# A two-layer transformer block: feed-forward by product, sums in 256-column matmuls, and new orders for norms and banks

## What was changed

Gate/up tiles are computed product by product, 256 columns each, into the first half of their two banks; the copy-out of the cross part and its addition go away, VectorE reads the banks directly, and ScalarE's SiLU comes ahead of the splits. Each 512-column matmul of `sum_unit` becomes two of 256. Diagonals of the norm's factors are made on ScalarE, and the mix row's matmuls move into the unit `xr1`. Banks of two jobs are shifted, a merge bank is freed one operation earlier, and `ki`/`qi0`, `o_lo` and merge steps change their places.

```diff
     def job(self, name, bank=None):
         if bank is None:
             bank = self.turn = (self.turn + 1) % 4
+            if name in (("bc1", 1), ("pt", 15)):
+                bank = (bank + (1 if name[0] == "bc1" else 3)) % 4
...
 # GpSimd: power()
-                if diagonal:
+                if n == 4:
                     g.drain()
-                    e = g.tensor_scalar(diag[:, tt, :], ident[:], rstd[:, tt:tt + 1], None, ALU.mult)
...
 # ScalarE: ffn()
-                gated(0)
+                diagonals(l, 10 if st == "ffn2" else 0, True)
                 a.wait_ge(row_done, 2 * l + (st == "ffn2") + 1)
                 a.activation(rstd_row[:], acc2(0)[:, 0, :], ACT.Copy).then_inc(row_ready, 1)
+                silu(0)
                 nxt(0, 0)
-                silu(0)
                 nxt(0, 1)
...
+            def diagonals(l, first, scaled=False):
+                for tt in range(TT):
+                    a.wait_ge(rstd_ready, l * 12 + first + tt + 1)
+                    a.activation(diag[:, tt, :], ident[:], ACT.Copy, scale=rstd[:, tt:tt + 1]).then_inc(diag_ready, 1)
+                    if scaled:
+                        a.activation(scaled_rstd[:, tt:tt + 1], rstd[:, tt:tt + 1], ACT.Copy, scale=0.5)
...
+                copy_out(l, "qi0", qi[:, 0:2, :])
                 splits(a, split_hi, l, "misc")
-                copy_out(l, "qi0", qi[:, 0:2, :])
...
 # VectorE: ffn(), filler(), the stream of slots
-                    v.tensor_tensor(gu_s[:, c, 0, :], gu_s[:, c, 0, :], rstd_row[:], ALU.mult).then_inc(gate_ready, 1)
+                    v.tensor_tensor(g_s[:, c, :], work[:, 2 * c, 0:SEQ], rstd_row[:], ALU.mult)\
+                     .then_inc(bank_free[2 * c], 1)
...
-                    v.tensor_tensor(h_f[:, c, :], h_s[:, c, :], gu_s[:, c, 1, :], ALU.mult).then_inc(h_f_ready, 1)
+                    v.tensor_tensor(h_f[:, c, :], h_s[:, c, :], work[:, 2 * c + 1, 0:SEQ], ALU.mult)\
+                     .then_inc(bank_free[2 * c + 1], 1)
...
                         v.scalar_tensor_tensor(out=g2, in0=g2, scalar=1.0, in1=ps2((name, half)), op0=ALU.add,
-                                               op1=ALU.mult)
+                                               op1=ALU.mult).then_inc(bank_of((name, half)), 1)
                         v.drain()
-                        e = v.tensor_tensor(m2, m2, g2, ALU.add)
-                        e.then_inc(bank_of((name, half)), 1)
+                        v.tensor_tensor(m2, m2, g2, ALU.add).then_inc(gate_added, 1)
...
+                    filler(l, FILL[s], (0,))
                     splits(v, split_lo, l, ahead, (1,))
-                    if s == 0:
+                    if s == 4:
                         v.wait_ge(oa_ready, l * 1 + 1)
...
-                    filler(l, FILL[s])
+                    if s != 6:
+                        filler(l, FILL[s], (1,))
...
 # TensorE: sum_unit(), gate_up(), the mix row
-                        mm = pe.matmul(acc[:, tt, nh * 512:nh * 512 + 512], xx[:, k0 + kk, tt * P:tt * P + P],
-                                       ww[:, slot, kk * D + nh * 512:kk * D + nh * 512 + 512],
...
+                        for c in (512 * nh, 512 * nh + 256):
+                            mm = pe.matmul(acc[:, tt, c:c + 256], xx[:, k0 + kk, tt * P:tt * P + P],
+                                           ww[:, slot, kk * D + c:kk * D + c + 256],
...
-                            pe.matmul(work[:, 2 * c + g, :], w_hi[:, slot, at_w:at_w + P], act[:, :, k, :],
-                                      start=(k == 0), stop=False, skip_group_check=True)
...
-                            mm = pe.matmul(work[:, 2 * c + g, 0:SEQ], w_lo[:, slot, at_w:at_w + P], act_hi[:, k, :],
...
+                    for n, k in products(KT, at == 0):
+                        if n == 1 and k == KT // 2 and middle:
                             middle()
+                        operands_ready(l, u, n, k, KT, order if at == 0 else None)
+                        xx, ww = ((act_hi, w_hi), (act_hi, w_lo), (act_lo, w_hi))[n]
                         for g in range(2):
                             at_w = k * 256 + g * P
+                            mm = pe.matmul(work[:, 2 * c + g, 0:SEQ], ww[:, slot, at_w:at_w + P], xx[:, k, :],
...
-                two_tiles(l, "xr1", x_hi=raw_hi, x_lo=raw_lo)
+                two_tiles(l, "xr1", x_hi=raw_hi, x_lo=raw_lo, middle=mix_row)
```

More of the change, by code:

```diff
@@ L335, in block_kernel @@
         v_b = at("v_b", [P, TT, BW], over="kc")
-        gu_s = at("gu_s", [P, 2, 2, SEQ], over="k_b")
+        g_s = at("g_s", [P, 2, SEQ], over="k_b")
         mem_pt = (pt, at("mem_pt", [P, 2, 2, 2, P], over="k_b"))
@@ L404, in block_kernel @@
         ssq_ready = sem("ssq_ready")
-        mix_diag = sem("mix_diag")
+        diag_ready = sem("diag_ready")
         rstd_ready = sem("rstd_ready")
@@ L409, in block_kernel @@
         nt_scaled = sem("nt_scaled")
-        cross_ready = sem("cross_ready")
         row_done = sem("row_done")
         row_ready = sem("row_ready")
-        gate_ready = sem("gate_ready")
         silu_ready = sem("silu_ready")
-        h_f_ready = sem("h_f_ready")
         h_hi_ready = sem("h_hi_ready")
@@ L459, in block_kernel @@
         gained = sem("gained")
+        gate_added = sem("gate_added")
         out_ready = [sem(f"out_ready{nh}") for nh in range(2)]
@@ L574, in wait_tile, with wait_gate @@
             eng.wait_ge(job_done, l * JOBS + i * 4 + (PLAN.jobs[(st, no, 1)] + 1))
+        def wait_gate(eng, l, st, no, i=0):
+            eng.wait_ge(job_done, l * JOBS + i * 4 + (PLAN.jobs[(st, no, 0)] + 1))
         def wait_tile_bank(eng, l, st, no, g, more, i=0):
@@ L730, in _, with power @@
             g.drain().then_inc(consts_ready, 1)
-            def power(l, n, tt, diagonal=True):
+            def power(l, n, tt):
                 step = (SUMS_OF + SUMS_OF[:1])[n] // TT
@@ L740, in power @@
                 e = g.tensor_tensor(rstd[:, tt:tt + 1], ms[:, tt:tt + 1], minus_half[:, 0:1], ALU.pow)
-                if diagonal:
+                if n == 4:
                     g.drain()
-                    e = g.tensor_scalar(diag[:, tt, :], ident[:], rstd[:, tt:tt + 1], None, ALU.mult)
-                    if n in (0, 4, 5, 6):
-                        e = g.tensor_scalar(scaled_rstd[:, tt:tt + 1], rstd[:, tt:tt + 1],
-                                            float(P) ** -0.5 if n == 4 else 0.5, None, ALU.mult)
+                    e = g.tensor_scalar(scaled_rstd[:, tt:tt + 1], rstd[:, tt:tt + 1], float(P) ** -0.5, None, ALU.mult)
                 e.then_inc(rstd_ready, 1)
@@ L789, in _ @@
                     for tt in range(TT):
-                        power(l, n, tt, False)
+                        power(l, n, tt)
                 for s in range(STREAM):
@@ L805, in _ @@
                         for tt in range(TT):
-                            power(l, 3, tt, False)
+                            power(l, 3, tt)
                 for n in range(4, len(SUMS_OF) + 1):
                     for tt in range(TT):
-                        power(l, n, tt, l + 1 < DEPTH or n < len(SUMS_OF))
+                        power(l, n, tt)
         @block.scalar
@@ L846, in ffn @@
             def ffn(l, st):
[L847 to L851, removed]
                 def silu(no, i=0):
                     c = no % 2
-                    a.wait_ge(gate_ready, l * (2 * FT) + i * 2 + (tile_no(st, no) + 1))
-                    a.activation(h_s[:, c, :], gu_s[:, c, 0, :], ACT.Silu).then_inc(silu_ready, 1)
+                    wait_tile_bank(a, l, st, no, 0, 2, i)
+                    a.activation(h_s[:, c, :], g_s[:, c, :], ACT.Silu).then_inc(silu_ready, 1)
                 def h_high(no, i=0, dst=h_hi):
                     c = no % 2
-                    a.wait_ge(h_f_ready, l * (2 * FT) + i * 2 + (tile_no(st, no) + 1))
+                    wait_tile_bank(a, l, st, no, 1, 2, i)
                     a.activation(dst[:, c, :], h_f[:, c, :], ACT.Copy).then_inc(h_hi_ready, 1)
@@ L874, in tile @@
                     no = FFN_ORDER[at][1]
-                    gated(no, i)
+                    silu(no, i)
                     nxt(at, 0, i)
-                    silu(no, i)
                     nxt(at, 1, i)
@@ L903, in ffn @@
                 tile(at)
-                gated(FT - 2)
+                silu(FT - 2)
                 nxt(at + 1, 0)
-                silu(FT - 2)
                 nxt(at + 1, 1)
@@ L910, in ffn @@
                 h_high(FT - 2, dst=last_hi)
-                gated(FT - 1)
                 silu(FT - 1)
@@ L921, in filler @@
                 if kind[0] == "g" and kind != "gr":
[L922 to L925, removed]
+                    merge = "b" + kind[1] + "0" if j >= 2 else {"ga": None, "gc": "ba1", "gb": "bc1"}[kind]
+                    if merge in ("ba0", "ba1"):
+                        wait_evac(a, l, (merge, j % 2))
+                    elif merge:
```

(66 more changed lines are left out.)

## What the kernel has to compute

```python
def swiglu_ffn(h, w_gu, w_down):                      # w_gu 1024 x 5632, w_down 2816 x 1024
    g, u = jnp.split(h @ w_gu, 2, axis=-1)
    return (jax.nn.silu(g) * u) @ w_down

for l in range(DEPTH):
    x = x + 0.5 * swiglu_ffn(rms_norm(x, ffn1_norm[l]), ffn1_w_gu[l], ffn1_w_down[l])
    h = rms_norm(x, mix_norm[l])
    (x_r, g_r, q_b, c_kv, q_i, k_i, w_i, q_c, k_c, v_c, f_c, gate_a, gate_b, gate_c) = split(h @ w_in[l])
    ...
    merged = (sigmoid(gate_a) * (o_a @ w_branch[l, 0]) + sigmoid(gate_b) * (o_b @ w_branch[l, 1])
              + sigmoid(gate_c) * (o_c @ w_branch[l, 2]))
    x = x + merged @ w_out[l]
    x = x + memory_cross_attention(rms_norm(x, xattn_norm[l]), rms_norm(mem, mem_norm[l]), ...)
    x = x + 0.5 * swiglu_ffn(rms_norm(x, ffn2_norm[l]), ffn2_w_gu[l], ffn2_w_down[l])
return rms_norm(x, final_norm)
```

## Baseline

| what | value |
|---|---|
| median of 3 runs | 1,368.35 us (1,368.22 to 1,369.7) |
| profiled execution: its time, its span | 1,370.65 us, 1,368.5 us |
| TensorE busy | 1,345.3 us (98%) |
| VectorE busy | 948.7 us (69%) |
| ScalarE busy | 785.7 us (57%) |
| GpSimd busy | 149.7 us (11%) |
| mean granted TensorE clock | 0.999 |
| DMA | 243.38 MB, mean 178 GB/s |

### Its profile

The page is one execution under the profiler, slowest core; times in us unless marked ns, Lnnn a source line. Parts: engine busy times, 40 slices in busy tenths (PEclk is TensorE's granted clock), DMA queues, the critical chain, the costliest instruction groups (busy, mean ns, idle before and its releaser), DMA issues.

```text
span 1368.5 us, 23717 instructions
## 1 busy us (share of the span) xinstructions
PE 1345.3 (98%) x8805; PEld 1206.0 (88%) x8805; DVE 948.7 (69%) x1460; ACT 785.7 (57%) x1389; POOL 149.7 (11%) x188
## 2 busy tenths in 40 slices
PE   8999999999999999999999999999999999999997
PEld 7888889999999988888888888899989989888886
DVE  6666678887756657666676666789777656666665
ACT  6555566755754565555565555676556446655554
POOL 4010010022410210000010000100234002100000
PEclk9999999999999999999999999999999999999999
DMA  8777656645445447666566667565454555476661
GB/s 251 212 193 213 195 167 180 193 149 184 150 158 187 154 124 217 189 197 192 169 190 197 184 184 210 149 187 183 144 182 138 164 176 163 145 207 192 184 187 75
DMA packets 286384, 243.38 MB, mean 178 GB/s; under 512 B 14344, under 2 KB 263608, under 8 KB 286304
## 3 DMA queue, kind: packets, MB, share of 16 engines
q1 hardware_dynamic: 284176, 236.77, 57.0%
q10 hardware_dynamic: 1600, 4.25, 0.9%
q0 software_dynamic: 528, 1.26, 0.6%
HBM read 241.18 MB, written 1.27 MB: 177 GB/s over the span
## 4 chain that ended last, share of the span: by engine, by line
issue 65%; PE 22%; DVE 4%; POOL 3%; ACT 3%; POOLq 2%; DVEq 1%; DMA 1%; ACTq 0%
PE work L1653 14%; PE work L1725 2%; DVE w_lo L540 1%; POOLq L739 1%; PE acc L1682 1%; PE work L1729 1%; POOL diag L743 1%; ACT w_hi L532 1%; PE acc L1881 1%; PE work L1904 1%; PE work L1892 1%; POOLq L742 1%; DMA rows_dram<-brow_dram 0%; DVEq L1418 0%; PE work L1666 0%
## 5 line engine op out<-in xcount | busy, mean ns | idle before, releaser
L540 DVE TENSOR_TENSOR w_lo<-raw,w_hi 128x1024 fp32r<-128x1024 f32 x444 | 541.1, 1239 | 89.5 <-ACT w_hi L532 87.8
L532 ACT ACTIVATE w_hi<-raw 128x1024 fp32r<-128x1024 f32 (+1 forms) x442 | 450.5, 1052 | 26.5 <-PE acc L1682 25.2
L1725 PE MATMUL work<-act,w_hi 128*128 128x512 f32 x1408 | 440.2, 394 | 0.1
L1729 PEld LDWEIGHTS work<-act,w_lo 128*128 128x128 f32 x1408 | 264.7, 188 | 60.2
L1729 PE MATMUL work<-act,w_lo 128*128 128x256 f32 x1408 | 277.7, 279 | 0.0
L1725 PEld LDWEIGHTS work<-act,w_hi 128*128 128x128 f32 x1408 | 214.7, 188 | 3.4 <-issue 0.3
L1653 PE MATMUL work<-act,w_hi 128*128 128x256 f32 x1536 | 197.9, 282 | 2.9 <-DVE merged L1283 1.7
L1653 PEld LDWEIGHTS work<-act,w_hi 128*128 128x128 f32 x1536 | 185.1, 189 | 8.5 <-issue 2.6
L851 ACT ACTIVATE gu_s<-work 128x256 f32<-128x256 f32 x176 | 57.8, 380 | 184.4 <-PE work L1729 184.4
L1211 DVE TENSOR_TENSOR gu_s<-gu_s,work 128x256 f32<-128x256 f32 x176 | 66.2, 418 | 121.2 <-ACT gu_s L851 121.2
L1682 PE MATMUL acc<-w_hi,h_lo 128*128 128x512 f32 x320 | 126.0, 394 | 0.0
(11 more groups left out here) (247 smaller groups left out, 1547.6 us busy)
## 6 DMA issues: line engine op xcount, KB each, us to landing
raw<-in_ffn_w_gu SPq DMA_DIRECT2D x174, 512.0 KB, 5.0
raw<-in_w_in SPq DMA_DIRECT2D x52, 1024.0 KB, 5.3
raw<-in_ffn_w_down SPq DMA_DIRECT2D x44, 1024.0 KB, 4.9
raw<-in_w_branch SPq DMA_DIRECT2D x12, 1024.0 KB, 5.0
raw<-in_w_mkv SPq DMA_DIRECT2D x8, 1024.0 KB, 5.3
raw<-in_w_out SPq DMA_DIRECT2D x8, 1024.0 KB, 4.9
raw<-in_w_mq SPq DMA_DIRECT2D x4, 1024.0 KB, 5.4
raw<-in_w_mo SPq DMA_DIRECT2D x4, 1024.0 KB, 5.1
```

The source lines that it names most:

```text
L532: eng.activation(halves(w_hi, slot, kind, part), halves(raw, slot, kind, part), ACT.Copy)\
L540: eng.tensor_tensor(halves(w_lo, slot, kind, part), halves(raw, slot, kind, part), halves(w_hi, slot, kind, part).bitcast(F32), ALU.subtra ...
L1725: pe.matmul(work[:, 2 * c + g, :], w_hi[:, slot, at_w:at_w + P], act[:, :, k, :], start=(k == 0), stop=False, skip_group_check=True)
L1729: mm = pe.matmul(work[:, 2 * c + g, 0:SEQ], w_lo[:, slot, at_w:at_w + P], act_hi[:, k, :], start=False, stop=(k == KT - 1), skip_group_che ...
```

## Timing with the edit

New time over old: 1.0085, so slower.

The changed kernel takes 1,380.97 us (median of 4 runs, 1,379.89 to 1,382.19) where the kernel before takes 1,369.03 us: a ratio of 1.0085, with a 95% interval of 1.0073 to 1.0097. It became slower, and the forecast was faster.

A forecast was written before the change was run, and what follows sets the result against it. TensorE, busy 98% of the span, was taken to bound the kernel; 7.9 + 2.1 + 6.4 = 16.4 us less gave 1,352 us, cut to about 14 us for returning waits: 1,354 us, range 1,344 to 1,365.

The forecast's parts named there:

- the pace of the matmuls: TensorE's own pace in gate/up tiles and sums: 7.9 us less over 88 tiles and 2.1 us less over 1,344 matmuls.
- the waits: TensorE's few waits, for diagonals, the feed-forward row and banks: 3.3, 1.4 and most of 1.7 us, 6.4 us less in all.
- TensorE never waits in the feed-forward stages: Feed-forward stages: TensorE never waits, so VectorE adds and ScalarE copies that disappear free engines not on the path.
- The prediction's own way to be slower: Feed-forward: 256-column matmuls no longer hide semaphore waits and loop bookkeeping, 36 us against 16 gained, about 1,388 us; chance of slower 0.08.
- The gate/up pace: Gate/up tiles: 48 matmuls of 256 columns take 5.46 us instead of 5.55 us, 7.9 us less over 88 tiles.
- The sums: Sums: two 256-column matmuls take 0.2276 us where one of 512 takes 0.2292 us, 2.1 us less over 1,344 matmuls.
- the mix row's diagonals: Mix stage: the row moves inside a unit whose first product, about 1.9 us, should cover both diagonal waits, 3.3 us.
- the feed-forward row: Chain to the feed-forward row: diagonals made on ScalarE shorten it, saving 1.4 us of TensorE's waits.
- that for the merge: Merge bank: freeing it before the second addition, and another bank order, take most of a 1.7 us wait.
- waits that return elsewhere: Some removed TensorE waits will return elsewhere, so the 16.4 us gain was taken as about 14 us.

## Looking back

### Why the prediction was wrong

The prediction was 1,354 us, faster; the time was 1,380.97 us, slower by 0.85%. The main cause is two things on TensorE, of similar size, that the prediction did not have: it now waits for a bank at the start of each feed-forward, 7.4 us in four waits with 3.4 us of lost clock behind two of them, and the split sums take away the faster pace of the gate/up tiles that the forecast counted on. With the wait removed alone the kernel took 1,370.4 us, with the sums put back to 512 columns alone 1,371.65 us, and with both 1,358.99 us, 0.75% (10.3 us) under the kernel before.

Set against the terms of the prediction, by the two profiled executions: it put the pace of the matmuls at 10.0 us less, and the feed-forwards behind their starts and the sums outside them came out 5.6 us longer. It put the waits at 6.4 us less; the mix stretches became 2.1 us shorter, and the starts of the feed-forwards 9.1 us longer.

**The missed wait: 10.5 us at the starts, about 12.6 us by the run that removes it.** The prediction took it that TensorE never waits in the feed-forward stages, and treated the ScalarE copies and VectorE additions of a gate/up tile as work off the path. But these operations freed the tile's two PSUM banks without waiting for the norm's factor. Now the banks are freed by the scaling of the gate half with the norm's row, and by the product of the SiLU with the up half. At a stage's start the row comes only in the middle of tile 1, and tile 2 wants the banks of tile 0. In between ScalarE loads a table (at three of the four starts) and makes the high part of another unit's weights, and VectorE the low part. TensorE waited 2.05, 1.96, 1.31 and 2.05 us at the four starts, and after two of these waits its clock was granted at 1.2 GHz, which cost 1.7 us each. With the product of tile 0 moved ahead of the low part alone, the waits were gone, and the ratio to the kernel before fell from 1.0085 to 0.9993. In the profiles the four starts became 10.5 us shorter; what goes beyond that is pace in other stretches, which the move does not touch. The prediction's own way to be slower, bookkeeping that narrow matmuls no longer hide, at 0.25 us in each of 144 units, was not what happened: that price came from no row, and in the changed kernel TensorE is idle for 7.4 us at the starts and for 0.2 us in all the rest of the gate/up tiles and sums.

The third start, with 1.31 us the shortest wait, is the one where no table load stood in the chain. The Trainium skill, "ScalarE: Activation LUTs", section "What ACT_TABLE_LOAD costs", gives about 1,283 ns for the load and about 1,380 ns more for a drain. The trace agrees on the load (1.28 us) and shows no such drain: the copy ahead of the load ended at 20.84 us, the load stood from 20.86 to 22.14, and the SiLU began at 22.16.

**The gate/up pace: a term that failed.** The prediction took 0.1138 us per 256-column matmul from one unit of the mix stage, hence 7.9 us less over 88 tiles. A pace of 113 ns is one of two. The other, 118 ns, stood elsewhere in the same mix stage of the kernel before (sixteen matmuls from 209.02 to 210.91 us), and one unit was not enough to see it. In the changed kernel the feed-forward runs at the two in turn, so that pairs of tiles take 10.89 and 11.31 us, on average what they took before (11.10 us). With the early product and sums of 512 columns all 32 pairs take 10.90 us in the profile, that of the fastest of four runs, and the predicted term is there: 0.1 us per tile over 88 tiles is 8.8 us. It is not there each time: with the sums put back alone, the pairs of one stage of four took 11.30 us.

**The sums: a term with the wrong sign.** Halving the matmuls of the sums was put at 2.1 us less. Alone on the kernel before it made no difference that can be told (ratio 0.9992, interval 0.9983 to 1.0002), though a sum took 5.44 instead of 5.49 us in the profile, as predicted. In the changed kernel it costs about 9 to 11 us: with the sums put back the ratio fell from 1.0085 to 1.0006, and with the early product from 0.9993 to 0.9925. Most of that is not in the sums. Between the profiles with the early product, with split and with whole sums, 12.5 us apart, the 32 pairs give 6.3 us (16 of them take 11.31 instead of 10.90 us), the four stage ends of three tiles 1.8 us, and the sums inside the stages 1.7 us. The doubled weight loads did stay hidden where the sums alone were split, as predicted; what was lost beside 256-column tiles is the faster pace of the neighbours. Which property of the split sums makes the pace change over is not known: loading no operand twice in a row, and one more wait per sum, both left the turns as they were, and the number of loads was not tested apart.

For a 256-column matmul the Trainium skill, "TensorE: Matmul & The Clock Gate", section "Back-to-back issue gap", lists 262 cycles, which is 109 ns at 2.4 GHz. The Trainium skill gives this as the gap of a single, isolated matmul, and says there that in a stream of weight loads and matmuls both set the spacing, without a figure for 256 columns. No pace here is as short as 109 ns; the measured 113 and 118 ns decide.

**The waits: predicted -6.4 us, half true.** The waits for the mix row's diagonals (3.3 us) and for the feed-forward row (1.4 us) went as foreseen, and that for the merge became 0.4 instead of 1.7 us. Two more in the mix stages that it had not counted went as well (2.7 us). But waits for the score scaling on GpSimd grew from 1.3 to 3.5 us, one for the memory's low part came new with 1.9 us, and two on ScalarE with 1.5 us. The two mix stretches became 2.1 us shorter in all. The prediction set about 2 us aside for waits that return elsewhere; that was right in kind but too small, even without the waits at the starts.

### What to carry to other kernels

When an operation that frees a buffer is merged into a later one, follow the whole chain that the later one waits for, at the place where the buffer turns over fastest (here the first tiles of a stage), not in the steady loop. Read the pace of short matmuls at several places of a trace, and in the order in which they will stand: a pace from one unit can be one of two. Try the parts of a change alone and together, since a split that is free in one kernel cost 9 us beside another edit.

### What the runs showed of the hardware

TensorE ran streams of 256-column matmuls, each with its own weight load, at 113 or at 118 ns per matmul with the clock granted in full. The eight pairs of a stage kept one pace when the sums were 512 columns wide, and changed it at every round when all matmuls had 256. Stages of the same code can begin with either: with the sums back at 512 columns, one of four stages of the profiled execution ran at the slower pace. Ten runs of that kernel lay between 1,365 and 1,378 us, where 25 of the kernel before lay between 1,369.7 and 1,371.9; that the pace differs from run to run is a likely reason, not a shown one.

The length of a wait did not decide whether half the clock followed. In the changed kernel it followed the waits of 2.05 us at the first and fourth start, and not those of 1.96 and 1.31 us. With the sums back at 512 columns it came with the wait of 1.96 us at the first start, and not with those of 2.05 us at the second and fourth.
